# Gathering the expert outputs of a decoder layer in three classes, with the rows of the last two expert steps added from the chip

## The diff under test

Tiles fall into three classes. For tiles 0 and 1 the gathers leave out what the last two steps make, for tiles 2 and 3 what the last step makes; they are issued as soon as the earlier steps' stores have landed and the room of their destination is free. A row that is left out is gathered from a row of zeros, now row 0 of `y_of_slot`. The rows left out are added from `y_rows` on the chip: a matrix of zeros and ones (`token_hot`), made once in step 2, picks them in a matmul into PSUM. The other five tiles are gathered after the last store. The order of the tiles is 0, 1, 2, 3, sample, 4, 5, 6, 7 in place of sample, 0 to 7, and tiles 3, 4, 6 and 7 are summed in PSUM in place of 1, 3, 5 and 6. VectorE weights each step's product one PSUM bank (512 columns) at a time, and `s_down` and `s_y_rows` count banks. `y_a` and `y_b` get homes by the order of the tail. The table of constants grows by 93 columns.

```diff
+LAST_STEPS = (STEPS - 2, STEPS - 1)
+TAIL_ORDER = (0, 1, 2, 3, NT, 4, 5, 6, 7)
+TAIL_PE = (3, 4, 6, 7)
+TAIL_EARLY, TAIL_MIDDLE = (0, 1), (2, 3)
+
+
+def held_from(i):
+
+    return P * (STEPS - 2 if i in TAIL_EARLY else STEPS - 1 if i in TAIL_MIDDLE else STEPS)
...
+        row_homes = [n * W_SLOT + k * D for n in range(4) for k in range(W_DOWN // D)] + [n * W_SLOT + W_DOWN + k * D for n in range(2) for k in range(2)]
+        y_a = {i: at(row_homes[2 * p], D) for p, i in enumerate(TAIL_ORDER)}
+        y_b = {i: at(row_homes[2 * p + 1], D) for p, i in enumerate(TAIL_ORDER)}
...
+        hot_jobs = [(i, q) for i in TAIL_EARLY + TAIL_MIDDLE for q in range(2) if q == 1 or i in TAIL_EARLY]
+        token_hot = {job: at(G + 5632 + n * P, P) for n, job in enumerate(hot_jobs)}
...
+        TAIL_BANKS = {0: 2, 1: 4, 2: 6, 3: 0, 4: 2, 6: 4, 7: 6}
+        TAIL_DVE = tuple(i for i in TAIL_ORDER if i not in TAIL_PE)
+        tail_banks = lambda i: psum[:, TAIL_BANKS[i]:TAIL_BANKS[i] + 2, :]
...
+            zeros = K("s_lt_t")[P - 1:P, :].unsqueeze(1).to_broadcast([1, KT, P])
+            pool.dma_start(y_of_slot[0:1, :].rearrange("a (k c) -> a k c", k=KT), zeros).then_inc(s_out_a, 16)
...
+            def store_rows(j):
+                pool.wait_ge(s_y_rows, 2 * (j + 1))
+                pool.dma_start(y_of_slot[1 + j * P:1 + (j + 1) * P, :], y_rows[:, j % 2, :]).then_inc(s_ys[j % 2], 16)
+
+            def gather_rows(i):
+                r = rows(i)
+                for n, y in enumerate((y_a, y_b)):
+                    at_pair = slot_i[0:r, n * TILES + i:n * TILES + i + 1]
+                    pool.indirect_dma_start(y[i][0:r, :], None, y_of_slot[0:1 + held_from(i), :], bass.IndirectOffsetOnAxis(at_pair, axis=0)).then_inc(s_yp[i], 16)
+
+            for j in range(STEPS):
                 if j + GATHERED_BEFORE < STEPS:
                     pool.wait_ge(s_x_slot_turned, j + 1)
                     gather_x(j + GATHERED_BEFORE)
                 if j >= GATHERED_BEFORE:
-                    stored = j - GATHERED_BEFORE
-                    pool.wait_ge(s_y_rows, stored + 1)
-                    pool.dma_start(y_of_slot[stored * P:(stored + 1) * P, :], y_rows[:, stored % 2, :]).then_inc(s_ys[stored % 2], 16)
+                    store_rows(j - GATHERED_BEFORE)
+            pool.wait_ge(s_ys[0], 16 * (STEPS // 2 - 1))
+            pool.wait_ge(s_ys[1], 16 * (STEPS // 2 - 1))
+            pool.wait_ge(s_out_a, 16 * 7)
+            pool.wait_ge(s_routed, SLOTS_KNOWN)
+            pool.wait_ge(s_gate_up, STEPS - 1)
+            for i in TAIL_EARLY:
+                gather_rows(i)
+            store_rows(STEPS - 2)
+            pool.wait_ge(s_gate_up, STEPS)
             pool.wait_ge(s_ys[0], 16 * (STEPS // 2))
+            gather_rows(TAIL_MIDDLE[0])
+            store_rows(STEPS - 1)
+            gather_rows(TAIL_MIDDLE[1])
             pool.wait_ge(s_ys[1], 16 * (STEPS // 2))
-            pool.wait_ge(s_routed, SLOTS_KNOWN)
             for i in TAIL_ORDER:
-                r = rows(i)
-                for n, y in enumerate((y_a, y_b)):
-                    at_pair = slot_i[0:r, n * TILES + i:n * TILES + i + 1]
-                    pool.indirect_dma_start(y[0:r, i, :], None, y_of_slot, bass.IndirectOffsetOnAxis(at_pair, axis=0)).then_inc(s_yp[i], 16)
+                if i not in TAIL_EARLY + TAIL_MIDDLE:
+                    gather_rows(i)
...
-                if j >= 1:
-                    pe.wait_ge(s_y_rows, j)
                 for c in range(2):
+                    if j >= 1:
+                        pe.wait_ge(s_y_rows, 2 * (j - 1) + c + 1)
                     for m in range(2):
                         for half in range(2):
                             mm = pe.matmul(psum[half_rows(half), 6 + c, :], hid_t[:, u, m, half_rows(half)],
                                            down_w[2 * u + half][:, m, c * 512:(c + 1) * 512], start=(m == 0), stop=(m == 1))
-                mm.then_inc(s_down, 1)
+                    mm.then_inc(s_down, 1)
...
+            def add_last_rows(i, q, first, last):
+                for c in range(2):
+                    mm = pe.matmul(tail_banks(i)[:, c, :], token_hot[i, q], y_rows[:, LAST_STEPS[q] % 2, c * 512:(c + 1) * 512],
+                                   start=first, stop=last)
+                return mm
+
+            pe.wait_ge(s_ids_known, TOKENS_OF_LAST_STEPS)
+            pe.wait_ge(s_hid, STEPS)
+            pe.wait_ge(s_y_rows, 2 * (STEPS - 1))
+            add_last_rows(0, 0, True, False)
+            pe.wait_ge(s_hid_t, STEPS)
+            add_last_rows(1, 0, True, False)
+            pe.wait_ge(s_y_rows, 2 * STEPS)
+            for i in TAIL_EARLY:
+                add_last_rows(i, 1, False, True).then_inc(s_y_sum_pe, 1)
+            add_last_rows(2, 1, True, True).then_inc(s_y_sum_pe, 1)
             for i in TAIL_PE:
-                if i == TAIL_PE[1]:
-                    pe.wait_ge(s_hid, STEPS)
-                if i == TAIL_PE[2]:
-                    pe.wait_ge(s_hid_t, STEPS)
-                if i == TAIL_PE[3]:
-                    pe.wait_ge(s_y_rows, STEPS)
-                add_on_pe(i, x1, True, False)
-            for i in TAIL_PE:
+                freed_by = {4: 0, 6: 1, 7: 2}
+                if i in freed_by:
+                    pe.wait_ge(s_y_sum, TAIL_DVE.index(freed_by[i]) + 1)
+                add_on_pe(i, x1[:, i, :], True, False)
+                if i in TAIL_MIDDLE:
+                    add_last_rows(i, 1, False, False)
                 pe.wait_ge(s_yp[i], 32)
-                add_on_pe(i, y_a, False, False)
-                add_on_pe(i, y_b, False, True).then_inc(s_y_sum_pe, 1)
+                add_on_pe(i, y_a[i], False, False)
+                add_on_pe(i, y_b[i], False, True).then_inc(s_y_sum_pe, 1)
...
+            step(dve.tensor_tensor(is_stored, row_of_slot, K("held_from"), ALU.is_lt))
+            step(dve.scalar_tensor_tensor(row_of_slot, row_of_slot, 1.0, is_stored, ALU.add, ALU.mult))
...
+                for c in range(2):
+                    at_c = slice(c * 512, (c + 1) * 512)
+                    dve.wait_ge(s_down, 2 * j + c + 1)
+                    own.wait(own.did(dve.scalar_tensor_tensor(y_rows[:, u, at_c], psum[:, 6 + c, :], weight_of[:, 0, j:j + 1],
+                                                              gate_m[:, 0, at_c], ALU.mult, ALU.mult)))
+                    dve.scalar_tensor_tensor(y_rows[:, u, at_c], psum[:, 6 + c, :], weight_of[:, 1, j:j + 1],
+                                             y_rows[:, u, at_c], ALU.mult, ALU.add).then_inc(s_y_rows, 1)
...
+            def mark_last_tokens():
+                of_last = slice(STEPS - 2, STEPS)
+                own.did(dve.tensor_scalar(last_own, K("last_caps"), float(BLK * (STREAM + 1)), all_ended, ALU.add, ALU.is_le))
+                own.did(dve.tensor_copy(last_id, ids_i[:, of_last]))
+                own.did(dve.tensor_tensor(last_used, weight_of[:, 0, of_last], weight_of[:, 1, of_last], ALU.add))
+                own.wait()
+                step(dve.scalar_tensor_tensor(last_own, last_used, 0.0, last_own, ALU.is_gt, ALU.mult))
+                step(dve.scalar_tensor_tensor(last_id, last_id, 1.0, last_own, ALU.add, ALU.mult))
+                step(dve.tensor_tensor(last_cut, over(last_id, 2, TILES), K("tile_start").unsqueeze(1).to_broadcast([P, 2, TILES]), ALU.subtract))
+                for i, q in hot_jobs:
+                    own.did(dve.tensor_scalar(token_hot[i, q], K("place_no"), last_cut[:, q, i:i + 1], None, ALU.is_equal))
...
+            def add_rows(i):
                 r = rows(i)
                 dve.wait_ge(s_yp[i], 32)
-                y = y_a[0:r, i, :]
+                x, y = x1[0:r, i, :], y_a[i][0:r, :]
                 if i == NT:
-                    own.wait(own.did(dve.tensor_tensor(y, y, y_b[0:r, i, :], ALU.add)))
+                    own.wait(own.did(dve.tensor_tensor(y, y, y_b[i][0:r, :], ALU.add)))
                     own.wait(own.did(dve.tensor_tensor(y, y, gate_m[0:r, 1, :], ALU.mult)))
                 else:
-                    own.wait(own.did(dve.tensor_tensor(x1[0:r, i, :], x1[0:r, i, :], y_b[0:r, i, :], ALU.add)))
-                dve.tensor_tensor(x1[0:r, i, :], x1[0:r, i, :], y, ALU.add).then_inc(s_y_sum, 1)
-
-            add_pair(TAIL_ORDER[0])
-            for p, i in enumerate(TAIL_ORDER):
-                if p + 1 < TILES and TAIL_ORDER[p + 1] not in TAIL_PE:
-                    add_pair(TAIL_ORDER[p + 1])
+                    own.wait(own.did(dve.tensor_tensor(x, x, y_b[i][0:r, :], ALU.add)))
+                last = dve.tensor_tensor(x, x, y, ALU.add)
+                if i in TAIL_EARLY + TAIL_MIDDLE:
+                    own.wait(own.did(last))
+                    dve.wait_ge(s_y_sum_pe, i + 1)
+                    last = dve.tensor_tensor(by_bank(x), by_bank(x), tail_banks(i), ALU.add)
+                last.then_inc(s_y_sum, 1)
+
+            def norm_and_scale(i):
                 r = rows(i)
```

(94 more changed lines are left out.)

## What the kernel has to compute

```python
def hmoe(h, w_rg, b_rg, w_re, b_re, w_eg, w_eu, w_ed):
    ...
    gates = jnp.sum(jax.nn.one_hot(eid, N_EXPERTS, dtype=jnp.float32) * weights[..., None], axis=-2)
    out = jnp.zeros_like(h)
    for e in range(N_EXPERTS):
        a = jax.nn.silu(h @ w_eg[e]) * (h @ w_eu[e])
        out = out + gates[..., e:e + 1].astype(h.dtype) * (a @ w_ed[e])
    return out
...
    h2 = modulate(rms_norm(x, norm2_g), sh_m, sc_m)
    x = x + g_m * hmoe(h2, w_rg, b_rg, w_re, b_re, w_eg, w_eu, w_ed)
...
    y_prompt = rms_norm(xp, final_norm_g)
    y_sample = rms_norm(xs, final_norm_g)
```

## Where the time went without the edit

| what | value |
| --- | --- |
| median of three runs | 1129.43 us |
| profiled execution, time | 1127.88 us |
| profiled execution, span | 1126.1 us |
| mean granted TensorE clock, share of full | 0.973 |
| TensorE busy | 1039.5 us (92%) |
| VectorE busy | 609.4 us (54%) |
| ScalarE busy | 420.3 us (37%) |
| GpSimd busy | 121.5 us (11%) |

### One profiled run, no edit

How to read it: one execution, slowest core, us unless ns; L and a number is a source line. 1 busy time by engine, 2 the same in 40 slices (tenths; PEclk the granted TensorE clock), 3 DMA queues, 4 the chain that set the end, 5 groups by cost and what they waited for, 6 DMA issues and landing times. The chain is left out here.

```text
span 1126.1 us, 15112 instructions
## 1 busy us (share of the span) xinstructions
PE 1039.5 (92%) x4912; PEld 483.5 (43%) x4912; DVE 609.4 (54%) x1344; ACT 420.3 (37%) x956; POOL 121.5 (11%) x196
## 2 busy tenths in 40 slices
PE   4899989999999998978999999988999999999945
PEld 1464433344454544644555444444333333333312
DVE  2600799999899999757774433343122232232246
ACT  5421752640586532656876222221111111111113
POOL 0302000000000022330000000011011111111042
PEclk9999999999999999889999999988899999999988
DMA  8704516530500031653000121157579596578248
GB/s 337 250 7 99 225 38 262 198 107 0 112 1 1 1 104 52 187 167 76 1 1 24 61 75 58 55 220 308 196 279 379 191 407 229 181 274 318 87 167 332
DMA packets 72566, 170.83 MB, mean 152 GB/s; under 512 B 26568, under 2 KB 43064, under 8 KB 62122
## 3 DMA queue, kind: packets, MB, share of 16 engines
q1 hardware_dynamic: 57996, 122.79, 30.9%
q0 software_dynamic: 14496, 47.12, 11.6%
HBM read 237.20 MB, written 23.91 MB: 232 GB/s over the span
## 5 line engine op out<-in xcount | busy, mean ns | idle before, releaser
L1514 PE MATMUL psum<-mem 128*64 128x512 f32 x768 | 172.3, 602 | 4.3 <-DMA mem<-in_w_exp_up 3.2
L1010 PE MATMUL psum<-mem 128*128 128x512 f32 (+1 forms) x384 | 147.8, 541 | 1.4 <-DVE mem L2082 0.8
L1030 PE MATMUL psum<-mem 128*128 128x512 f32 x320 | 140.7, 595 | 0.0
L1403 PE MATMUL psum<-mem 128*128 128x512 f32 x256 | 113.1, 595 | 0.6 <-issue 0.6
L1010 PEld LDWEIGHTS psum<-mem 128*128 128x128 f32 x384 | 71.6, 190 | 69.0 <-issue 58.9
L1514 PEld LDWEIGHTS psum<-mem 128*64 128x64 f32 x768 | 53.8, 138 | 104.6 <-issue 100.7
L1030 PEld LDWEIGHTS psum<-mem 128*128 128x128 f32 x320 | 59.9, 190 | 77.6 <-issue 76.3
L1538 PE MATMUL psum<-mem 128*64 128x512 f32 x384 | 87.6, 598 | 2.4 <-DVE mem L2615 2.4
L2623 DVE TENSOR_TENSOR mem<-psum,mem 128x256 f32<-128x256 f32 x24 | 10.2, 425 | 144.1 <-ACT mem L2022 144.1
L2178 DVE TENSOR_SCALAR_CACHE_REDUCE marks<-mem,top_try_low 128x384 uint16<-128x384 uint16 (+2 forms) x96 | 84.5, 942 | 0.6
L2613 DVE SCALAR_TENSOR_TENSOR mem<-psum,mem 128x1024 f32<-128x1024 f32 x24 | 30.8, 1284 | 90.8 <-PE psum L1538 90.8
(11 more groups left out here) (409 smaller groups left out, 1421.4 us busy)
## 6 DMA issues: line engine op xcount, KB each, us to landing
mem<-in_w_exp_gate SPq DMA_DIRECT2D x48, 1024.0 KB
mem<-in_w_exp_up SPq DMA_DIRECT2D x48, 1024.0 KB
mem<-in_w_exp_down SPq DMA_DIRECT2D x48, 1024.0 KB
mem<-in_w_ada SPq DMA_DIRECT2D x24, 1024.0 KB, 15.1
y_of_slot<-mem POOLq DMA_DIRECT2D x24, 512.0 KB, 4.3
mem<-in_x_prompt SPq DMA_DIRECT2D x16, 512.0 KB, 5.3
mem<-in_w_in SPq DMA_DIRECT2D x3, 2048.0 KB, 7.7
h_rows<-mem POOLq DMA_DIRECT2D x8, 512.0 KB, 2.9
```

The source lines that it names most:

```text
L1010: mm = pe.matmul(bank[0:rows(i), 0:width], h_t[:, k, cols(i)], w[:, k, 0:width], start=(k == 0), stop=(k == KT - 1))
L1030: mm = pe.matmul(bank[:, 0:n_t], w[:, k, c0:c0 + P], h_t[:, k, t0:t0 + n_t], start=(k == 0), stop=(k == KT - 1))
L1403: mm = pe.matmul(psum[0:r, 2 * (p % 2) + c, :], mix_t[:, k, cols(i)], w_out[:, k, c * 512:(c + 1) * 512], start=(k == 0), stop=(k == KT - 1))
L1514: mm = pe.matmul(psum[half_rows(half), 2 + u, :].rearrange("p (n f) -> p n f", n=2), x_slot_t[:, u, k, half_rows(half)], gate_up_w[2 * u + ...
```

## Timing with the edit

The edit saved 0.52% of the run time.

The changed kernel took 1121.74 us (median of 13 runs, 1118.97 to 1125.16) beside 1127.93 us for the kernel before on the same chip (13 runs, 1126.12 to 1132.58). The ratio is 0.9948, 95% interval 0.9935 to 0.9962: about 6 us less. The profiled execution after took 1120.99 us, its span is 1119.2 us in place of 1126.1; TensorE is busy 1053.2 us (94%), VectorE 625.3 us (56%), the mean granted clock is 0.974.

The account below looks back on a forecast made before the run. The prediction took the tail of gathers behind the last store, sharing the DMA engines with output stores, as the bound. Moving 4.2 MB (11.1 us) out takes 11 us off the 1129.4 us median: 1118.5 us, between 1113 and 1124.

Parts of the forecast that it names:

- the half per cent: Whole kernel: chance 0.83 of being faster by over 0.5%, 0.11 of staying within 0.5%, 0.06 of being slower.
- the late gathers: Tail: ten gathers behind the last store begin near 1084, are out by 1097, and the last lands near 1106.
- sum, square, scaling and store: End of the tail: the sum on TensorE, square, scaling and store take about 9 us, ending at 1115.
- The earlier last weighting: Before the last store: weighting by bank saves some 3 us, given back as the store stands behind tile 2's gathers.
- VectorE's longer tail: VectorE gains three adds; its tail of about 30 us from 1076 gives 1109, close but not the bound.
- The rival story: Last store waits for two queued gathers at 11.34 us each, landing near 1102; median 1139 us; slower had chance 0.06.

## Looking back

### Why the prediction was right in direction and too large in size

**Main cause.** The kernel became faster because the gathers of four of its nine tiles, 4.2 MB, were issued before the last expert step's store had landed, into a stretch in which the DMA engines had been mostly idle (busy 14% of the time from 1060 to 1070 us, 31% from 1070 to 1090). The last gather was issued at 1097.88 us of the span in place of 1106.14 and landed near 1108.0 in place of 1117.48. With these early gathers and the on-chip addition of the rows that they leave out undone, and all else of the change kept, the kernel took 0.9989 of the time before (0.9978 to 1.0001), against 0.9948 (0.9935 to 0.9962) with them. So undoing them costs 4.6 of the 5.9 us (0.0041 and 0.0052 of 1128).

Two things remain open about it. Without the early gathers TensorE worked on a row of 44 matmuls without a gap, so part of the 4.6 us could be this row's. With TensorE's sums of x1 moved ahead of its waits as well, the kernel stayed at 0.9989 (0.9973 to 1.0005), but the matmuls that were left ran slower; at their usual 0.44 us each they would have ended 2.1 us earlier. By this estimate some 2.5 of the 4.6 us are left to the gathers. Nor do the runs separate the bytes on the DMA engines from GpSimd's issuing, which takes about 1.25 us a gather (0.95 and 0.30 between two): of the 9.5 us by which the last landing came earlier, 8.3 are its earlier issue.

**Where it came out smaller.** The prediction said 11 us less; 6.2 us were measured between the medians, at 1121.74 us. The forecast of 1118.5 us was counted from 1129.43, the median of three runs of the kernel before, and thirteen runs gave 1127.93; this moved the measured time 1.5 us towards the forecast, which is luck. The gain is 0.52% (0.38 to 0.65%), so it is not clear of the half per cent to which the prediction gave 0.83. Two terms of its sum were mis-sized.

1. It had the late gathers, those of the five tiles behind the last store, begin near 1084 and the last one land near 1106. They began at 1086.4 and the last landed near 1108.0. The prediction had named the cause, that the last step's store stands behind a tile's gathers, but had sized its landing too short: it was ready at 1076.56, issued at 1079.79 and landed 6.3 us later. With that store alone put ahead of those gathers it landed in 2.9 us, and the kernel took 0.9907 (0.9885 to 0.9928) of the time before, 4.6 us less than with the change as made. The Trainium skill ("DMA: Bandwidth & Descriptors", section "Two DMAs through the same engine are not ordered") says that within one queue of one DMA engine descriptors start in order, though a later one need not wait for an earlier one's writes; the two landings of the same 512 KB store agree with that start in order. The same page, section "Anatomy of one DMA — SWDGE (gpsimd) path", puts a DMA from GpSimd at 2.0 us plus its bytes over 436 GB/s, by estimate 3.2 us for this store: the store issued ahead of the gathers agrees with its 2.9 us, the one behind them does not.
2. It allowed about 9 us for sum, square, scaling and store behind the last landing. They took 11.2 us (1119.2 - 1108.0), 8.6 us before. The change gave the last tile's sum to TensorE, which takes tile 6, then tile 7's x1, then tile 7's rows one behind the other, from tile 6's landing at 1104.24 until 1113.15. With only the last tile summed by VectorE the kernel took 0.9913 (0.9893 to 0.9933), 3.9 us less than with the change as made.

The two terms are 2.0 and 2.2 us in the trace, the whole distance between the predicted end of the span, 1115, and the measured 1119.2. By their ratios the runs that removed them gained more than that, 4.6 and 3.9 us. The second is loosely known: its interval ends 0.0002 below that of the changed kernel, and its traced execution is only 1.5 us shorter. What part of the gains is the gathers meeting fewer output stores was not separated, and the two were not tried together, so they need not add up.

**What held.** The earlier last weighting was expected to be given back. Weighting by bank, 512 columns at a time as TensorE finishes them, gained 3.8 us in the kernel before by itself (0.9966, 0.995 to 0.9983), but undoing it in the changed kernel cost 0.9 us (0.9956, 0.9939 to 0.9973), where the last store was waiting behind gathers anyway. The interval leaves room for more than 0.9 us, and the two results overlap, so this is the likely reading, not a proof. VectorE's longer tail was forecast to be close to the bound but not it; it was not the bound, as it had gaps of 2.3, 2.4 and 3.7 us behind 1098. The rival story, a last store held until 1102 and a slower kernel, did not come: the gathers ahead of the store landed in 4.7 and 6.0 us each, not 11.34.

**What the parts are worth.** The parts do not add up. The small edit of weighting by bank, alone, has nearly two thirds of the whole gain; together with the new order of the tiles and of their sums, but without the early gathers, it came to 0.9989. So the new order seems to cost some 2.6 us (0.0023 of 1128), which would fit the gain from giving the last tile back to VectorE. This is not shown: the two intervals overlap narrowly, and the new order was not tried alone.

### What to carry to other kernels

Traffic moved into a stretch where the DMA engines are idle paid here, but the last transfer that others wait for should be issued ahead of every transfer of the same queue that can wait: the order of two lines on GpSimd was worth 4.6 us, nearly as much as the whole change. The work behind the last landing should be the shortest there is: two adds of 1.2 us on VectorE were better than a row of identity matmuls that stands behind another tile's. A gain upstream, such as 3.8 us from weighting by bank, may count for less where its result has to stand in the next queue.

### What the runs showed that was not expected

The granted clock of TensorE in the tail changed with its waits. In the kernel before it was 0.75 between 1090 and 1107, with a wait of 12.3 us until 1095.50; in the changed kernel the waits for gathers in this stretch are 2.6 us at most, the clock is 1.00, and a matmul of the tail takes 0.44 us. With the last tile summed by VectorE, TensorE had waited 3.67 us, and the next eight such matmuls took 6.31 us, 0.79 each, at a granted clock of 0.58. Its weight loads there (PEld) come 0.85 us apart:

```profile
1105.80 0.33 PEld L1604 LDWEIGHTS psum<-mem,const 128*128 128x128 f32 x1 [0.52 <-issue]
1106.65 0.33 PEld L1604 LDWEIGHTS psum<-mem,const 128*128 128x128 f32 x1 [0.52 <-issue]
```

In the changed kernel they come 0.43 us apart:

```profile
1098.67 0.19 PEld L1604 LDWEIGHTS psum<-mem,const 128*128 128x128 f32 x1 [0.24 <-issue]
1099.10 0.19 PEld L1604 LDWEIGHTS psum<-mem,const 128*128 128x128 f32 x1 [0.24 <-issue]
```

The factor of two is that between the two levels of the clock, 1.2 and 2.4 GHz; the 0.79 us a matmul is a mean over a stretch that was mostly, not wholly, at the lower one. The Trainium skill ("TensorE: Matmul & The Clock Gate", section "Part 1: The HAM clock gate") has the same two levels, 1.2 GHz when idle and 2.4 GHz when busy; the slow matmuls behind these waits agree. The length of the wait alone does not tell: in the changed kernel a wait of 2.60 us was followed by twelve matmuls in 5.42 us at 1.00, with the weighting in one operation a wait of 2.50 us by sixteen in 5.35 us at 0.68, where sixteen of the same kind took 3.65 us at 1.00 before.

A sum on TensorE right behind a wait for a DMA can therefore cost nearly twice its usual time, 6.31 us in place of 3.5. And moving work out of TensorE's row can slow what is left there: without the early gathers, and with x1 added ahead of the waits, TensorE had a wait of 4.83 us ahead of its last sixteen matmuls, and these took 9.18 us.
